# Feed-forward stage of a decoder layer: product banks in rotation, combinations moved ahead of the input splitting, square sums on TensorE, more elementwise work on GpSimd

## The chip, the cores and the metric

The kernel runs on one core of one Trainium2 chip. The metric is the device time of one execution in microseconds (us); smaller is better. TensorE does the matmuls (PE in the profile, its weight loads PEld), VectorE (DVE) and GpSimd (POOL) do elementwise work, ScalarE (ACT) does copies, squares, roots and silu, and SyncE (SP) issues the loads and stores.

## The reference, cut to what matters

One decoder layer: a token-mixing half (projection, attention, a linear recurrence) and then the channel-mixing half, which is all that the change touches:

```
h = _rmsnorm(x, g_pre_ffn) * (1.0 + sc_f) + sh_f
gate, up = jnp.split(jnp.einsum('btd,df->btf', h, w_ffn_in), 2, axis=-1)
f = jnp.einsum('btf,fd->btd', jax.nn.silu(gate) * up, w_ffn_out)
x = x + gt_f * _rmsnorm(f, g_post_ffn)
```

All in float32, with D = 1024, 2816 hidden columns and 2056 tokens (2048 of the prompt and 8 samples).

## The kernel before, in words

The feed-forward stage takes the tokens in three groups G (NGR) of two halves n of 344, 342 and 342 tokens, and the hidden columns in 22 tiles t of 128 (FT). A unit u = 22 G + t is one tile of one group; there are 66. In a unit, gate and up of both halves are made with seven products j = 0 to 6 instead of eight (a 2x2 scheme of Strassen's kind). Product p = 7u + j sums four slices of depth; each slice is three matmuls, high x high, high x low and low x high, because each float32 operand is split into a high part (a copy by ACT in the matmul's own format, c_hi for weights, T_hi for h) and a low part (the remainder, by POOL as c_lo or by DVE or POOL as T_lo). So a product is 12 matmuls of 128 x 342 or 344.

Around the products, for each unit:

- DVE makes sums of the raw weights (`s_add`: s3, s1, s2, s4) and, from the products, the seven combinations `comb`, in this order: c11 (needs product 2), u2 (3), t, c22 and u4 (4), c21 (5), c12 (6). ACT's `first_product` copies product 0 to pu ahead of them. c11 and c12 are gate's halves, c21 and c22 those of up.
- ACT applies silu to each gate half, DVE multiplies by up (`gated`), ACT copies the high part (`high_f`), DVE makes the low part (`low_f`).
- The output weights of the unit are split too: `high_o` on ACT, `low_o` on POOL, in two buffers.
- Every second unit (u even, the units of a pair are u-2 and u-1) PE works off 16 output tiles, 6 matmuls each, between its products (`spots`); DVE adds each to y (`collect`). A tile of the pair's second unit needs that unit's low_f and low_o.

At a turn (the last unit of a group, u = 21 and 43) the next group's h is split beside the products: T_hi on ACT, T_lo and the sums t1 to t4 on DVE, T_lo2 and T_lo4 on POOL. In the first three units of the next group the old group is closed: ACT squares y (`squares`) and applies the gate (`gate`), DVE adds up the squares (`tree`), PE sums over partitions with a matrix of ones (`sum`), ACT takes the root, DVE the reciprocal (`inverse`), then multiplies (`scale`) and adds the residual x (`output`). In the last group this stands at the kernel's end.

Each engine runs its own list in the order written; there is no scheduler. Products use four PSUM banks, A, Dk, B, C, A, B, C for j = 0 to 6, output tiles four (YB) in turn. A product waits until the combination that read its bank before is done; a tile, until its bank was collected.

Of the kernel before, what the change touches and what calls it, by code (L numbers as in the profile page):

```python
# [1851 lines left out]
YB = 4  # L1852
# [4 lines left out]
def ffn(nc, mods, io):  # L1857
# [29 lines left out]
    with ExitStack() as ctx:  # L1887
# [137 lines left out]
        def _(pool):  # L2025
# [12 lines left out]
            def low_t(G, j):  # L2038
# [12 lines left out]
            for u in range(NU4):  # L2051
                turn = group(u) + 1 if u % FT == FT - 1 and u + 1 < NU4 else None
# [17 lines left out]
        def _(pe):  # L2070
            def product(p):
                u, j = p // NPR, p % NPR
                G, W, r = group(u), HW[group(u)], p % NR
# [55 lines left out]
        def _(act):  # L2129
# [66 lines left out]
            def root(G, n):  # L2196
# [17 lines left out]
            for u in range(NU4):  # L2214
                G, t = group(u), u % FT
                turn = G + 1 if t == FT - 1 and u + 1 < NU4 else None
                if u:
# [405 lines left out]
```

## Time and profile before

| what | us |
|---|---|
| median of 3 runs (2884.13 to 2891.91) | 2889.93 |
| the profiled execution's own time | 2890.9 |
| its span | 2888.8 |
| feed-forward stage in the span | about 1346 to 2888.8 |
| PE busy in the span | 2571.6 (89%) |
| DVE, ACT, POOL busy | 2006.8, 1289.4, 1280.2 |

PE is busy nearly all the time, but busy is not full speed: the page also gives the TensorE clock that was granted (PEclk, 1.00 is 2.4 GHz, 0.50 is 1.2 GHz). In the 40 slices of the page PE has nines along each group of the feed-forward stage and dips at the stage's start, at the two turns (about 1816 to 1936 and 2320 to 2440 us) and at the end.

### The profile page before, as it was taken

The numbers are of one execution on the slowest core, as the hardware profiler recorded it, in microseconds if no ns is written. First come the engines' busy times: TensorE is split into PE (matmuls) and PEld (weight loads), VectorE is DVE, ScalarE is ACT, GpSimd is POOL, SyncE is SP. The second block draws the span as 40 slices with busy tenths as digits, with TensorE's granted clock in tenths as the row PEclk, the third lists the DMA queues.
The fourth block names the chain that finished last, engine by engine and source line by source line (L and its number), as shares of the span: only waits on it lengthen the run. The fifth ranks groups of instructions, "written<-read, shape, count | busy, mean of one in ns | idle before, by whom it ended". The sixth has DMA issues, their size and how long they took to land. (4 is left out here: it accounts for less than half of the span.)

```text
span 2888.8 us, 42580 instructions
## 1 busy us (share of the span) xinstructions
PE 2571.6 (89%) x15492; PEld 2394.7 (83%) x15492; DVE 2006.8 (69%) x2686; ACT 1289.4 (45%) x2228; POOL 1280.2 (44%) x741
## 2 busy tenths in 40 slices
PE   5999999758888959996899999779999977999995
PEld 2999999747777747774799999779999977999995
DVE  2597789657767746744677777787777778777776
ACT  3456545347777754453433333343333334333333
POOL 1575567222323211001666556546655654665561
PEclk8999999979999979997999999889999998999997
DMA  5355445253333236964132222134222213322222
GB/s 213 121 176 168 130 142 173 71 135 84 90 98 94 60 99 196 278 184 122 59 127 73 80 67 88 44 103 147 74 81 67 88 44 102 108 74 80 67 74 85
DMA packets 199097, 315.37 MB, mean 109 GB/s; under 512 B 18210, under 2 KB 156194, under 8 KB 189938
## 3 DMA queue, kind: packets, MB, share of 16 engines
q1 hardware_dynamic: 174578, 295.80, 32.4%
q10 hardware_dynamic: 24320, 16.87, 2.2%
q8 instruction: 130, 2.13, 0.3%
q14 instruction: 69, 0.57, 0.1%
HBM read 266.29 MB, written 46.37 MB: 108 GB/s over the span
## 5 line engine op out<-in xcount | busy, mean ns | idle before, releaser
L2030 POOL TENSOR_TENSOR p_c_lo<-p_graw,p_c_hi 128x512 fp32r<-128x512 f32 x198 | 296.4, 1504 | 265.9 <-ACT p_c_hi L2138 265.9
L2030 POOL TENSOR_TENSOR p_c_lo<-ffn_wraw,p_c_hi 128x512 fp32r<-128x512 f32 x198 | 275.6, 1403 | 293.7 <-ACT p_c_hi L2138 293.7
L328 POOL TENSOR_TENSOR p_w_lo<-p_wraw,p_w_hi 128x1024 fp32r<-128x1024 f32 x100 | 295.6, 2966 | 211.9 <-ACT p_w_hi L389 211.7
L2112 PE MATMUL p_y<-p_f_hi,p_o_hi 128*128 128x342 f32 (+1 forms) x1056 | 341.5, 323 | 14.2 <-POOL p_o_lo L2035 14.2
L2112 PE MATMUL p_y<-p_f_lo,p_o_hi 128*128 128x342 f32 (+1 forms) x1056 | 340.0, 322 | 0.0
L2112 PE MATMUL p_y<-p_f_hi,p_o_lo 128*128 128x342 f32 (+1 forms) x1056 | 339.5, 322 | 0.0
L2355 DVE TENSOR_TENSOR p_y<-p_y 128x342 f32<-128x342 f32 (+1 forms) x480 | 234.3, 507 | 99.5 <-PE p_y L2112 99.5
L349 PE MATMUL p_proj<-p_h_hi,p_w_hi 128*128 128x412 f32 (+1 forms) x800 | 285.1, 356 | 15.5 <-POOL p_w_lo L328 15.2
L349 PE MATMUL p_proj<-p_h_lo,p_w_hi 128*128 128x412 f32 (+1 forms) x800 | 280.2, 350 | 0.0
L349 PE MATMUL p_proj<-p_h_hi,p_w_lo 128*128 128x412 f32 (+1 forms) x800 | 280.2, 350 | 0.0
L2138 ACT ACTIVATE p_c_hi<-p_graw 128x512 fp32r<-128x512 f32 x198 | 119.9, 621 | 341.1 <-DVE p_graw L2292 239.8
L2035 POOL TENSOR_TENSOR p_o_lo<-ffn_wraw,p_o_hi 128x1024 fp32r<-128x1024 f32 x66 | 173.2, 2624 | 156.8 <-ACT p_o_hi L2145 156.8
L2338 DVE TENSOR_TENSOR p_f_lo<-p_cg,p_f_hi 128x342 fp32r<-128x342 f32 (+1 forms) x132 | 164.4, 1245 | 103.1 <-ACT p_f_hi L2163 103.1
L2138 ACT ACTIVATE p_c_hi<-ffn_wraw 128x512 fp32r<-128x512 f32 x198 | 120.3, 622 | 249.4 <-DVE ffn_wraw L2292 121.7
L2112 PEld LDWEIGHTS p_y<-p_f_hi,p_o_hi 128*128 128x128 f32 x1056 | 201.4, 191 | 19.4 <-issue 18.9
L2093 PE MATMUL p_b<-p_T_hi,p_c_hi 128*128 128x342 f32 (+1 forms) x528 | 173.7, 329 | 44.0 <-DVE p_cg L2327 42.3
L2112 PEld LDWEIGHTS p_y<-p_f_lo,p_o_hi 128*128 128x128 f32 x1056 | 201.1, 190 | 0.0
L2112 PEld LDWEIGHTS p_y<-p_f_hi,p_o_lo 128*128 128x128 f32 x1056 | 200.9, 190 | 0.0
L2093 PE MATMUL p_c<-p_T_hi,p_c_hi 128*128 128x342 f32 (+1 forms) x528 | 172.0, 326 | 23.3 <-DVE p_cg L2327 12.6
L2093 PE MATMUL p_a<-p_T_hi,p_c_hi 128*128 128x342 f32 (+1 forms) x528 | 171.4, 325 | 19.8 <-DVE p_T_lo L2380 16.5
L2093 PE MATMUL p_b<-p_T_hi,p_c_lo 128*128 128x342 f32 (+1 forms) x528 | 172.4, 327 | 0.0
L2093 PE MATMUL p_b<-p_T_lo,p_c_hi 128*128 128x342 f32 (+1 forms) x528 | 172.0, 326 | 0.0
(313 smaller groups left out, 7098.7 us busy)
## 6 DMA issues: line engine op xcount, KB each, us to landing
p_wraw<-w_in SPq DMA_DIRECT2D x100, 512.0 KB, 4.8
p_graw<-w_ffn SPq DMA_DIRECT2D x33, 1024.0 KB, 5.0
ffn_wraw<-w_ffn SPq DMA_DIRECT2D x65, 512.0 KB, 3.6
ffn_wraw<-w_ffn SPq DMA_DIRECT2D x32, 1024.0 KB, 5.3
p_ada<-w_ada SPq DMA_DIRECT2D x32, 512.0 KB, 4.4
z<-p_zout SPq DMA_DIRECT2D x48, 206.0 KB, 2.8
p_ada_ring<-w_ada SPq DMA_DIRECT2D x4, 2048.0 KB, 21.7
p_mix<-mix SPq DMA_DIRECT2D x16, 512.0 KB, 6.1
```

The lines of the kernel that those rows point to most:

```text
L328: pool.tensor_tensor(w_lo[s][:], wraw[:, s, :], w_hi[s][:].bitcast(F32), ALU.subtract).then_inc(lo_done, 1)
L349: mm = pe.matmul(proj[n % 2][:, 0:W], a[n % RW][:, ks], b[g % 2][:, k, 0:W], start=i == 0, stop=i == 3 * KT - 1)
L2030: pool.tensor_tensor(c_lo[r][:], source(p), c_hi[r][:].bitcast(F32), ALU.subtract).then_inc(S["lo"], 1)
L2035: pool.tensor_tensor(o_lo[u % 2][:], oraw, o_hi[u % 2][:].bitcast(F32), ALU.subtract).then_inc(S["olo"], 1)
L2093: mm = pe.matmul(out[:, 0:W], a[r][:, k, :], b[j][:, k, 0:W], start=i == 0, stop=i == 11)
L2112: mm = pe.matmul(Y[q % YB][:, 0:W], a[s][:, m, :], b[s][:, n, 0:W], start=s == 0 and i == 0, stop=s == 1 and i == 2)
L2138: act.activation(c_hi[p % NR][:], source(p), ACT.Copy).then_inc(S["hi"], 1)
L2338: dve.tensor_tensor(f_lo[u % 2][:, n, 0:W], cg[n][:, 0:W], f_hi[u % 2][:, n, 0:W].bitcast(F32), ALU.subtract).then_inc(S["f"], 1)
L2355: dve.tensor_tensor(to, to, part, ALU.add).then_inc(S["yadd"], 1)
```

## The change: what it does, and the diff

- Products rotate through five banks, Z[p % 5], and output tiles through three (8 in all, as before). Product p now waits for whatever read product p - 5.
- On DVE at the turns c11 stands ahead of T_lo1 and t3, and t2 behind u4. In all units c11 stands ahead of s1.
- `tree` goes: PE sums all eight slices of the squares itself, 8 matmuls with the ones matrix for each half instead of 1. These sums stand at other places, behind products 0 and 3 of the unit (before: 3 and 6).
- POOL takes T_lo6 and, of each group, one of the two `output`s (128 x 2752 in one instruction; half 1, in the last group half 0).
- `high_o(u)` of odd units goes from inside unit u, ahead of `high_f(u, 0)`, to the start of unit u+1, behind `silu(u, 1)`. `low_o` keeps its place on POOL.
- ACT's root and gate of the old group change places: root 0 ahead of gate 0, root 1 in the same unit, gate 1 one unit later.

```diff
-YB = 4
+YB = 3
+ZB = 5
...
-            if u % FT == 1 and u > FT and j in (3, 6):
+            if u % FT == 1 and u > FT and j in (0, 3):
...
         def product(p):
-                out = (A, Dk, B, C, A, B, C)[j]
+                out = Z[p % ZB]
...
-                if j < 4:
-                    wait_comb(pe, u - 1, ("t", "u4", "c21", "c12")[j])
-                if j == 4:
-                    pe.wait_ge(S["p1"], u + 1)
-                if j == 5:
-                    wait_comb(pe, u, "c11")
-                if j == 6:
-                    wait_comb(pe, u, "u2")
+                if p >= ZB:
+                    v, i = (p - ZB) // NPR, (p - ZB) % NPR
+                    if i == 0:
+                        pe.wait_ge(S["p1"], v + 1)
                     else:
+                        wait_comb(pe, v, (None, "u4", "c11", "u2", "t", "c21", "c12")[i])
...
-                    wait_ep(pe, G, f"tree{n}")
-                    mm = pe.matmul(Y[q % YB][:, 0:W], mods["ones"][:], ssum[n][:, 0:W], start=True, stop=True)
+                    pe.wait_ge(S["sq"], 2 * G + n + 1)
+                    for k in range(KT):
+                        mm = pe.matmul(Y[q % YB][:, 0:W], mods["ones"][:], E[n][:, k, 0:W], start=k == 0, stop=k == KT - 1)
...
+            def output(G, n):
+                W = HW[G]
+                wait_ep(pool, G, f"scale{n}")
+                pool.wait_ge(e_in[n], 16 * E_LOADS["x", G])
+                pool.tensor_tensor(E[n][:, :, 0:W], E[n][:, :, 0:W], y[:, :, n, 0:W], ALU.add).then_inc(S["t_pool"], 1)
...
-                if u % 2:
+                if u:
                     low_o(u - 1)
                 low_w(NPR * u + 5)
                 low_w(NPR * u + 6)
+                if u == 0:
+                    low_t(0, 6)
+                if G and t == 2:
+                    output(G - 1, 1)
                 low_w(NPR * (u + 1))
+                if G and t == 0:
+                    low_t(G, 6)
...
-                if u % 2:
-                    low_o(u)
+            low_o(NU4 - 1)
+            output(NGR - 1, 0)
...
                 if u:
                     silu(u - 1, 1)
-                if u % 2:
                     high_o(u - 1)
...
-                if u % 2:
-                    high_o(u)
                 high_f(u, 0)
```

Three places of the order. The first is ACT, units 17 and 18, a plain pair: c_hi is a weight slice's high part, cg a silu, o_hi the output weights' high part, f_hi that of silu(gate) x up. Before:

```order
L2138 ACTIVATE p4_c_hi3<-ffn_wraw0 128x512
L2145 ACTIVATE p4_o_hi1<-ffn_wraw0 128x1024
L2163 ACTIVATE p4_f_hi1<-p4_cg0 128x344
L2138 ACTIVATE p4_c_hi4<-p4_s3 128x512
L2156 ACTIVATE p4_cg1<-p4_cg1 128x344
L2138 ACTIVATE p4_c_hi5<-ffn_wraw0 128x512
L2151 ACTIVATE p4_pu<-p4_a 128x344
```

And now:

```order
L2164 ACTIVATE p4_c_hi3<-ffn_wraw0 128x512
L2189 ACTIVATE p4_f_hi1<-p4_cg0 128x344
L2164 ACTIVATE p4_c_hi4<-p4_s3 128x512
L2182 ACTIVATE p4_cg1<-p4_cg1 128x344
L2171 ACTIVATE p4_o_hi1<-ffn_wraw0 128x1024
L2164 ACTIVATE p4_c_hi5<-ffn_wraw0 128x512
L2177 ACTIVATE p4_pu<-p4_z1 128x344
```

The high part of the output weights moved behind the second silu (cg1).

The second is DVE in unit 21, the first turn, from T_lo0 on: E0 and E1 rows are t1, t3, t2; s3 and ffn_wraw rows are weight sums; cg0, pu, tt, up2 are c11, u2 (u4), t, c22. Before:

```order
L2380 TENSOR_TENSOR p4_T_lo0<-p4_E0,p4_T_hi0 128x4x342
L2363 TENSOR_TENSOR p4_E0<-p4_E1,p4_E0 128x4x342
L2366 TENSOR_TENSOR p4_E1<-p4_E1 128x4x342
L2285 TENSOR_TENSOR p4_s3<-ffn_wraw0 128x512
L2380 TENSOR_TENSOR p4_T_lo1<-p4_E0,p4_T_hi1 128x4x342
L2369 TENSOR_TENSOR p4_E0<-p4_E1,p4_E0 128x4x342
L2288 TENSOR_TENSOR ffn_wraw0<-ffn_wraw0 128x512
L2327 TENSOR_TENSOR p4_cg0<-p4_pu,p4_b 128x344
L2327 TENSOR_TENSOR p4_pu<-p4_pu,p4_c 128x344
```

And now:

```order
L2406 TENSOR_TENSOR p4_T_lo0<-p4_E0,p4_T_hi0 128x4x342
L2389 TENSOR_TENSOR p4_E0<-p4_E1,p4_E0 128x4x342
L2310 TENSOR_TENSOR p4_s3<-ffn_wraw0 128x512
L2353 TENSOR_TENSOR p4_cg0<-p4_pu,p4_z4 128x344
L2406 TENSOR_TENSOR p4_T_lo1<-p4_E0,p4_T_hi1 128x4x342
L2392 TENSOR_TENSOR p4_E1<-p4_E1 128x4x342
L2313 TENSOR_TENSOR ffn_wraw0<-ffn_wraw0 128x512
L2353 TENSOR_TENSOR p4_pu<-p4_pu,p4_z0 128x344
L2353 TENSOR_TENSOR p4_tt<-p4_pu,p4_z1 128x344
L2353 TENSOR_TENSOR p4_up2<-p4_tt,p4_z3 128x344
L2353 TENSOR_TENSOR p4_pu<-p4_pu,p4_z3 128x344
L2395 TENSOR_TENSOR p4_E0<-p4_E1,p4_E0 128x4x342
```

c11 moved up by four rows; u4, the last pu row, stands behind T_lo1 and t3.

The third is POOL in unit 24, as it is now (before, the E1 row was on DVE); E1 with y is the residual of half 1:

```order
L2053 TENSOR_TENSOR p4_o_lo1<-ffn_wraw0,p4_o_hi1 128x1024
L2048 TENSOR_TENSOR p4_c_lo5<-ffn_wraw0,p4_c_hi5 128x512
L2048 TENSOR_TENSOR p4_c_lo0<-ffn_wraw0,p4_c_hi0 128x512
L2066 TENSOR_TENSOR p4_E1<-p4_E1,p4_y 128x2752
L2048 TENSOR_TENSOR p4_c_lo1<-p4_graw1,p4_c_hi1 128x512
L2048 TENSOR_TENSOR p4_c_lo2<-p4_graw1,p4_c_hi2 128x512
```

One instruction of 2752 elements now stands between the weights' low parts.

## Rows read from the trace of the kernel before

**Rows 1.** Stretches: us, then busy (instructions) of PE, PEld, DVE, ACT, POOL; PEclk; DMA

```profile
1420.00:1816.00 396.00, 396.00 (x2514) 395.72 (x2513) 284.06 (x444) 133.09 (x244) 226.81 (x150) 1.00 0.25 83
1816.00:1856.00 40.00, 23.39 (x127) 22.62 (x126) 31.06 (x25) 17.70 (x24) 26.18 (x12) 0.82 0.14 46
1886.00:1936.00 50.00, 32.38 (x160) 31.22 (x159) 44.23 (x46) 24.00 (x41) 23.57 (x13) 0.83 0.42 138
2240.00:2450.00 210.00, 175.13 (x1038) 172.76 (x1037) 164.30 (x206) 82.13 (x133) 112.08 (x66) 0.92 0.25 81
```

**Rows 2.** Timeline of PE at the first turn: start, length, [idle before, released by]

```profile
1833.77 0.63 PE L2093 MATMUL p_b<-p_T_hi,p_c_hi 128*128 128x344 f32 x1 [8.87 <-DVE p_cg L2327]
1841.13 0.39 PE L2093 MATMUL p_a<-p_T_hi,p_c_hi 128*128 128x342 f32 x1 [1.30 <-DVE p_tt L2327]
1853.91 0.62 PE L2112 MATMUL p_y<-p_f_hi,p_o_hi 128*128 128x344 f32 x1 [6.45 <-POOL p_o_lo L2035]
...
1893.19 0.62 PE L2093 MATMUL p_b<-p_T_hi,p_c_hi 128*128 128x342 f32 x1 [4.67 <-DVE p_cg L2327]
...
1911.74 0.62 PE L2093 MATMUL p_c<-p_T_hi,p_c_hi 128*128 128x342 f32 x1 [6.93 <-DVE p_cg L2327]
1927.84 0.62 PE L2093 MATMUL p_b<-p_T_hi,p_c_hi 128*128 128x342 f32 x1 [6.02 <-DVE p_cg L2327]
```

**Rows 3.** Timeline of a plain pair; last row: output weights' low parts, min/median/max ns

```profile
2125.80 1.05 ACT L2145 ACTIVATE p_o_hi<-ffn_wraw 128x1024 fp32r<-128x1024 f32 x1
...
2128.22 0.49 ACT L2156 ACTIVATE p_cg<-p_cg 128x342 f32<-128x342 f32 x1 [0.48 <-DVE p_cg L2327]
...
2129.07 2.66 POOL L2035 TENSOR_TENSOR p_o_lo<-ffn_wraw,p_o_hi 128x1024 fp32r<-128x1024 f32 x1
...
2131.85 0.19 PEld L2112 LDWEIGHTS p_y<-p_f_hi,p_o_hi 128*128 128x128 f32 x1 [0.22 <-issue]
...
L2035 POOL TENSOR_TENSOR p_o_lo<-ffn_wraw,p_o_hi x18: 2402/2534/2675, 1442.1 to 1790.2; 128x1024 fp32r<-128x1024 f32 x18
```

**Rows 4.** Timeline at the first turn: two low parts of h, on POOL and DVE

```profile
1835.99 3.13 POOL L2042 TENSOR_TENSOR p_T_lo<-p_E,p_T_hi 128x1368 fp32r<-128x1368 f32 x1
...
1837.69 2.87 DVE L2380 TENSOR_TENSOR p_T_lo<-p_E,p_T_hi 128x1368 fp32r<-128x1368 f32 x1 [3.44 <-ACT p_T_hi L2176]
```

**Rows 5.** Timeline of DVE in unit 21: the sum t1

```profile
1824.74 2.53 DVE L2363 TENSOR_TENSOR p_E<-p_E 128x1368 f32<-128x1368 f32 x1
```

**Rows 6.** Groups by line, 1800 to 1960 us: busy us, mean ns | idle before

```profile
L2176 ACT ACTIVATE p_T_hi<-p_E 128x1368 fp32r<-128x1368 f32 x7 | 9.3, 1332 | 3.7 <-DVE p_E L2363 3.7
...
L2193 ACT ACTIVATE p_y<-p_y,gate_f 128x344 f32<-128x344 f32 x16 | 7.8, 567 | 0.0
...
L2418 DVE TENSOR_TENSOR p_E<-p_E,p_y 128x1376 f32<-128x1376 f32 x4 | 6.2, 1580 | 0.0
...
L2388 DVE TENSOR_TENSOR p_E<-p_E 128x688 f32<-128x688 f32 x2 | 4.8, 2396 | 0.1
L2397 DVE RECIPROCAL p_rstd<-p_rstd 128x344 f32<-128x344 f32 x2 | 4.6, 2304 | 3.1 <-ACT p_rstd L2202 3.1
...
L2386 DVE TENSOR_TENSOR p_E<-p_E 128x1376 f32<-128x1376 f32 x2 | 3.2, 1582 | 0.0
...
L2392 DVE TENSOR_TENSOR p_ssum<-p_E 128x344 f32<-128x344 f32 x2 | 3.0, 1482 | 0.1
```

**Rows 7.** Timeline of PE at the program's start: float32 matmuls in a row

```profile
34.56 13.90 PE L112 MATMUL p_prow<-p_ada_ring,silu_c 128*9 128x512 f32 x32
```

**Rows 8.** Timeline of DVE at the kernel's end

```profile
2836.11 0.51 DVE L2327 TENSOR_TENSOR p_tt<-p_pu,p_a 128x342 f32<-128x342 f32 x1 [1.36 <-PE p_a L2093]
...
2840.12 0.51 DVE L2327 TENSOR_TENSOR p_cg<-p_pu,p_c 128x342 f32<-128x342 f32 x1
...
2866.32 3.08 DVE L2404 TENSOR_TENSOR p_y<-p_y,p_rstd 128x1368 f32<-128x1368 f32 x2
...
2878.11 3.01 DVE L2415 TENSOR_TENSOR p_E<-p_E,p_y 128x2736 f32<-128x2736 f32 x1
```

More of the change, by code:

```diff
@@ L1912, in ffn @@
         f_lo = [buf(f"f_lo{i}", [P, 2, HM], F32R) for i in range(2)]
-        ssum = [buf(f"ssum{n}", [P, HM]) for n in range(2)]
         rstd = [buf(f"rstd{n}", [P, HM]) for n in range(2)]
-        A, B, C, Dk = bank("a"), bank("b"), bank("c"), bank("d")
+        Z = [bank(f"z{i}") for i in range(ZB)]
         Y = [bank(f"y{i}") for i in range(YB)]
@@ L1954, in wait_tp, with wait_t_low, on_pool, wait_out @@
         def wait_tp(e, G, name):
-            e.wait_ge(S["t_pool"], len(TP) * G + TP[name])
+            e.wait_ge(S["t_pool"], TP[name, G])
         def wait_ep(e, G, name):
-            e.wait_ge(S["ep"], len(EP) * G + EP[name])
+            e.wait_ge(S["ep"], len(EP) * G + (EP if G + 1 < NGR else EP_LAST)[name])
+        def wait_t_low(e, G, j):
+            if j % 2 or not j:
+                wait_td(e, G, f"lo{j}")
+            else:
+                wait_tp(e, G, f"lo{j}")
+        def on_pool(G, n):
+            return (n == 1) == (G + 1 < NGR)
+        def wait_out(e, G, n):
+            if on_pool(G, n):
+                wait_tp(e, G, "out")
+            else:
+                wait_ep(e, G, "out")
+        def summed(e, G, n):
+            e.wait_ge(S["tile"], order.index(("sum", G, n)) + 1)
         def wait_raw(e, u):
@@ L2051, in _ @@
             for u in range(NU4):
-                turn = group(u) + 1 if u % FT == FT - 1 and u + 1 < NU4 else None
-                if u % 2:
+                G, t = group(u), u % FT
+                turn = G + 1 if t == FT - 1 and u + 1 < NU4 else None
+                if u:
                     low_o(u - 1)
@@ L2223, in _ @@
                     high_t(G, 6)
-                if G and t == 1:
-                    squares(G - 1, 1)
-                if G and t == 2:
-                    root(G - 1, 1)
+                if ends is not None:
+                    squares(ends, 1)
                 first_product(u)
@@ L2235, in _ @@
                     high_t(0, 4)
+                if ends is not None:
+                    root(ends, 0)
+                if G and t == 2:
+                    gate(G - 1, 1)
                 high_w(NPR * (u + 1))
@@ L2240, in _ @@
                     high_t(0, 5)
-                if G and t == 1:
-                    gate(G - 1, 0)
+                if ends is not None:
+                    gate(ends, 0)
                 silu(u, 0)
@@ L2251, in _ @@
                     high_t(turn, 3)
-                if G and t == 1:
-                    root(G - 1, 0)
+                if ends is not None:
+                    root(ends, 1)
                 high_w(NPR * (u + 1) + 3)
@@ L2437, in _ @@
                     gated(u - 1, 1)
-                if G and t == 0:
-                    low_t(G, 6)
-                if ends is not None:
-                    tree(ends, 0)
-                if late is not None:
-                    inverse(late, 1)
                 collect(u, 0)
@@ L2446, in _ @@
                     low_f(u - 1, 1)
+                if late is not None:
+                    inverse(late, 1)
                 s_add(u, "s4")
@@ L2457, in _ @@
                 s_add(u + 1, "s3")
+                if ends is not None:
+                    inverse(ends, 0)
+                collect(u, 2)
+                comb(u, "c11")
                 if turn:
                     low_t(turn, 1)
-                    t_add(turn, "t2")
+                    t_add(turn, "t3")
                 if u == 0:
                     low_t(0, 5)
-                if ends is not None:
-                    tree(ends, 1)
-                collect(u, 2)
                 s_add(u + 1, "s1")
-                if late is not None:
-                    output(late, 1)
-                comb(u, "c11")
                 comb(u, "u2")
                 collect(u, 3)
-                if turn:
-                    low_t(turn, 3)
-                if u == 0:
-                    low_t(0, 6)
                 comb(u, "t")
@@ L2478, in _ @@
                 comb(u, "u4")
+                if turn:
+                    t_add(turn, "t2")
                 if ends is not None:
-                    inverse(ends, 0)
+                    scale(ends, 0)
                 collect(u, 4)
                 s_add(u + 1, "s2")
-                if turn:
-                    t_add(turn, "t4")
                 comb(u, "c21")
                 gated(u, 0)
-                if ends is not None:
-                    scale(ends, 0)
+                if turn:
+                    low_t(turn, 3)
                 collect(u, 5)
```

69 lines of the change are left out of this document (28 added, 41 removed).

## The prediction

> **What bounds the kernel now.** I read the windows by stage first. In the middle of a token group PE is busy without a gap: 2514 matmuls in 396.0 us at a granted clock of 1.00, 0.1575 us each [rows 1]. There no other engine's work counts unless it comes late. At the first turn the windows hold 127 matmuls in 40 us and 160 in 50 us; at 0.1575 us they are worth 20.0 and 25.2, so 20.0 + 24.8 = 44.8 us are lost. The second turn holds 1038 in 210 us, worth 163.5: 46.5 lost. These 91 us are what the change can win, besides the stage's start and the tail.
>
> Then I read PE's own timeline for who released it [rows 2]. The six stops of the first turn make 34.2 us. Four end with a half of gate (p_cg: c11 or c12), 26.5 us; one with t, 1.30; one with the output weights' low part, 6.45. The rest of the loss is the clock: the first matmul behind a long stop takes 0.62 us, behind the stop of 1.30 only 0.39. From 1833.77 to 1841.13 - 1.30 = 1839.83 PE did products 5 and 6 of unit 21, 24 matmuls, worth 24 x 0.1575 + 0.16 = 3.9 us, in 6.06: a stop of 4 us or more costs about 2.1 us of low clock (1.2 GHz) behind it.
>
> Last I read a plain pair for what is just in time there [rows 3]. The low part of the output weights ends at 2129.07 + 2.66 = 2131.73, and the weight load of the first tile that needs it comes 0.12 us later, after 0.22 us of idle. So this chain already decides when the pair's tiles go on. Whatever lengthens it is paid in full, in each pair.
>
> **The change part by part.** *Plain pairs.* The high part of the odd unit's output weights (1.05 us) moves on ACT from 2125.80 to behind the second silu, which in the row lasts from 2128.22 to 2128.71 [rows 3]. ACT takes the copy next, where silu's end minus the overlap of 0.09 stands: 2128.62 to 2129.67. POOL starts the low part 0.07 later, at 2129.74 instead of 2129.07. With the shortest duration, 2.40 [rows 3], it ends at 2132.14, 0.41 later than now. With 2.66 it is 0.67. Against that, s1 stands behind c11 now and can let POOL and with it s2 go some 0.2 us earlier, which would carry silu along: 0.15 to 0.2. I take 0.3; both ends are 0 and 0.67. Of 32 pairs that start inside a group or behind a turn's first units 28 are plain (units 22, 44, 24, 46 are walked below): 28 x 0.3 = **+8.4** (0 to +18.8). In odd units product 6 now waits for u4, which needs product 4; DVE needs three combinations of 0.51 [rows 8] for it, 1.5 us, and product 5 lasts 12 x 0.1575 = 1.9; with the signal's 0.1 and the weight load ahead of the product PE loses 0 to 0.1. That lies inside the wait for the low part, at no cost; without that cover, 33 x 0.1 = 3.3.
>
> *Turn, units 21 and 22.* Product 5 no longer waits for c11, so it runs at once; but product 6 now waits for u4. DVE reaches it so: t1 ends at 1824.74 + 2.53 = 1827.27 [rows 5]; T_hi1 on ACT (1.33 [rows 6]) to 1828.65, c11 and s3 in its shadow; then T_lo1 and t3 (1.58 each, the uncontended length of such an add [rows 6]), s1 (0.7), u2, t, c22, u4 (2.1): 1834.5. PE therefore stops 8.0 us where it stopped 8.87, one product further on. Behind u4 DVE and POOL meet. The rows show what then happens: POOL's T_lo2 holds from 1835.99 to 1839.12, and DVE's T_lo3, begun at 1837.69, ends 1.44 us behind that end [rows 4]. DVE waited for the whole of POOL's instruction. The Trainium skill (SBUF — State Buffer, Who interferes with whom) gives the same rule for a DVE instruction with two SBUF inputs against a GpSimd one that reads SBUF: the one that starts first keeps the pair of ports for its whole instruction. The trace agrees, 1.44 us behind the end. For the 2752 elements that the change gives POOL the rule has DVE wait out all of them, as in my sum below; by the longest wait that the rows show, 3.1 us, each turn's second half would cost 2.9 less and the sum give 2922.
>
> With each waiting for the other in turn (in this stretch of the timeline POOL's weight slice takes 1.15 and its T_lo 3.0 once granted, DVE's share 0.4 to 1.44) I walk on: t2 1836.0, s2 1837.65, the gated product 1841.0, T_lo3 1843.6, low_f 1845.1, t4 (behind T_lo4) 1849.55, T_hi5 1850.9, T_lo5 1852.5, c12 1853.0, silu 1853.5, the output weights' high part 1854.5, low part (2.40) 1856.95. Today it ends at 1853.77. The tiles of unit 22 that wait for it start 3.2 us later. Bounds: with no meeting at all 1852.7 (-1.2); one more T_lo in the way 1858.7 (+4.9). Two turns: **+6.4** (-2.4 to +9.8). T_lo6 leaves DVE, where nothing waits for it behind this point; on POOL it is done some 10 us before product 6 of unit 22.
>
> *Turn, units 23 and 24.* DVE loses the trees, 3.2 + 4.8 + 3.0 = 11.0 us, and one residual, 2 x 1.58 = 3.2 [rows 6]. PE gains sums: a float32 pass of 512 columns takes 13.90 / 32 = 0.434 us [rows 7], two passes of 342 columns 0.58, eight slices 4.64, so 2 x (4.64 - 0.58) = 8.1 us per turn. In unit 23 the stop of 4.67 and its low clock go, and the sums come: PE is at product 0 of unit 24 at 1900.9 instead of 1898.8 (times as in the rows, without the 3.2). Products 0 to 3 run; product 4 waits for c12 of unit 23, which I put at 1909.4, behind scale and residual of half 0. That stop shrinks from 6.93 to 0.9. Product 4 ends at 1911.4, tiles follow, three banks' worth, until 1916.0. The fourth needs a bank back, and on DVE its first collect stands behind u4 of unit 24. That is late: silu, low_f and inverse (2.30 [rows 6]) to 1915.95, s4 1916.6, then ACT's weight slice (0.6) and, new at this place, the gate of half 1 (7.8 / 2 = 3.9 [rows 6]) to 1921.1, scale (3.08 [rows 8]) to 1924.2. Now POOL's residual starts, and s3 and c11 pass on DVE, but s1 adds two SBUF inputs and meets it. POOL's lengths give 3.0 for 1368 elements [rows 4] and 2.2 for 1024 once granted, so 6.0 for 2752: to 1930.8. Then s1, u2, t, c22, u4, one collect: the fourth tile starts at 1933.9. The weight slices queued behind the residual on POOL are for unit 25, 20 us later. Today product 5 starts at 1927.84, with that tile done: 1933.9 + 0.94 - 1927.84 = +7.0. If POOL let DVE through, it would be +1.4; if DVE's relief all came to count, the other way (below). Two turns: **+14.0** (+2.8 without the meeting).
>
> *Tail.* Product 4 of the last unit ends at 2836.1 [rows 8], so PE is at the tiles' wait 24 x 0.1575 + 0.47 later, 2840.3. c12 ends at 2840.63 [rows 8]; silu 0.5, high part 1.05, low part 2.40: 2844.6. PE stops 4.3 us where today it doesn't, and restarts at the low clock: 4.3 + 2.1 = +6.4. Behind the tiles squares, gate, root and inverse follow as now, with 2 x 4.64 us of sums for the trees; I put half 0's scale at 2875.7. POOL's residual then holds to 2881.8, the second scale ends at 2884.8, the last residual (0.23 + 3.01 [rows 8]) at 2888.1, now 2881.12: **+7.0** (+3.3 if POOL holds nothing up, +8).
>
> *Start of the stage.* T_lo1 no longer stands behind t3 and comes some 1 us earlier; T_lo6, 3.1 us on POOL [rows 4] behind a weight slice, comes 1.5 later. I estimate **+1** (-2 to +3).
>
> The sum: 8.4 + 6.4 + 14.0 + 7.0 + 1 = +36.8. The profiled execution took 2890.9 us (2888.8 of span and 2.1 around it), 1 us above the median of the runs. 2890.9 + 36.8 = **2928**.
>
> **The rivals.**
> - *POOL's residual holds nothing up.* For it: no row shows an instruction as long as 2752 elements. Against it: 3.13 us were kept whole [rows 4]. The turns fall to 2 x (3.2 + 1.4), the tail to 3.3: 2890.9 + 8.4 + 9.2 + 3.3 + 1 = 2913.
> - *DVE's relief comes to count in full (faster).* DVE gives up 11.0 + 3.2 and T_lo6 (1.6 to 2.4), 16 us in each turn, and 27.8 us of PE's stops there end with DVE [rows 2]. If PE's sums lie in what idle is left, 2 x 16 = 32 us come back against 8.4 + 7 + 1: 2875. It decides at the fourth tile of unit 24: collected by 1917, this rival holds.
> - *Half of that relief* gives back 16 against the same 16.4: 2891, no change.
> - *The chains are longer still.* 0.67 in each plain pair, 3.3 for product 6 uncovered, 4.9 in the first halves: 2928 + 10.4 + 3.3 + 3.4 = 2945.
>
> **How the numbers follow.** I give my forecast 0.42, the residual that holds nothing up 0.19, longer chains 0.12, half the relief 0.11, the full relief 0.16. Most rests on who is late at the fourth tile, which no row of before shows. About 0.3%, 9 us, is what a measurement of this kernel tells from no change. Slower: 0.42 + 0.19 + 0.12 = 0.73; same 0.11; faster 0.16. The forecast's own range is 2912 to 2946, from the bounds of its terms. The range that leaves out 2 in 10 reaches down to the half relief and up to the longer chains: 2886 to 2948.
>
> **What would show it.** Plain pairs: the idle before the tile's weight load grows from 0.22 to about 0.5. Unit 21: PE's stop sits at product 6, released by u4. Unit 22: the tiles start 3 us later against product 2's end, released by POOL. Unit 24: PE stops inside the tiles, some 15 us, while POOL's residual takes 6 us and a weight sum on DVE ends with it. Tail: a stop of 4 us ahead of the last tiles. I am wrong if PE passes the four tiles of unit 24 without a stop, or if POOL's residual and DVE's s1 overlap freely.

## The result, and the profile after

The changed kernel takes 2929.5 us (median of 4 runs, 2927.86 to 2931.97), the kernel before 2890.92 beside it: a ratio of 1.0135, 95% interval 1.0112 to 1.0159. It is slower by about 39 us where 37 were forecast. The profiled execution took 2927.86, its span is 2925.7.

The windows of the profile after (columns as in [rows 1]) show where. The group has 2488 matmuls in the 396 us that held 2514, and in the second stretch, from the turn's second half, PE is idle for 20 of 60 us:

```profile
1420.00:1816.00 396.00, 394.64 (x2488) 391.61 (x2488) 292.21 (x436) 132.70 (x240) 222.06 (x150) 1.00 0.24 82
...
1886.00:1946.00 60.00, 40.07 (x214) 36.00 (x213) 36.93 (x40) 28.23 (x46) 28.56 (x16) 0.86 0.39 123
```

The timeline of PE after, first turn, answers to [rows 2]:

```profile
1838.02 0.62 PE L2118 MATMUL p_z<-p_T_hi,p_c_hi 128*128 128x344 f32 x1 [7.79 <-POOL p_c_lo L2048]
1860.38 0.62 PE L2137 MATMUL p_y<-p_f_hi,p_o_hi 128*128 128x344 f32 x1 [12.34 <-POOL p_o_lo L2053]
...
1916.32 0.40 PE L2118 MATMUL p_z<-p_T_hi,p_c_hi 128*128 128x342 f32 x1 [1.04 <-DVE p_cg L2353]
...
1920.23 0.40 PE L2137 MATMUL p_y<-p_f_hi,p_o_hi 128*128 128x342 f32 x1 [1.31 <-POOL p_o_lo L2053]
...
1940.43 0.65 PE L2137 MATMUL p_y<-p_f_hi,p_o_hi 128*128 128x342 f32 x1 [17.58 <-DVE p_y L2379]
```

The stops of 8.87, 6.45, 4.67, 6.93 and 6.02 have become 7.79, 12.34 and 17.58, beside short ones of 1 us. That of 12.34 is the 6.45 of before grown longer: tiles of unit 22 that wait for the low part of the output weights. That of 17.58 is new in kind: the fourth tile of unit 24 waits for the first collect. What stands behind the first two is seen in the timeline after of POOL and DVE in unit 21 (a weight slice, u4, T_lo4, t4, the output weights' low part):

```profile
1827.12 2.17 POOL L2048 TENSOR_TENSOR p_c_lo<-ffn_wraw,p_c_hi 128x512 fp32r<-128x512 f32 x1 [0.46 <-ACT p_c_hi L2164]
...
1837.37 0.51 DVE L2353 TENSOR_TENSOR p_pu<-p_pu,p_z 128x344 f32<-128x344 f32 x1
...
1848.14 3.34 POOL L2060 TENSOR_TENSOR p_T_lo<-p_E,p_T_hi 128x1368 fp32r<-128x1368 f32 x1
...
1848.48 4.45 DVE L2399 TENSOR_TENSOR p_E<-p_E 128x1368 f32<-128x1368 f32 x1
...
1857.89 2.35 POOL L2053 TENSOR_TENSOR p_o_lo<-ffn_wraw,p_o_hi 128x1024 fp32r<-128x1024 f32 x1 [6.41 <-ACT p_o_hi L2171]
```

What stands ahead of the first collect of unit 24 is seen in the timeline after of ACT, DVE and POOL there (gate of half 1, its scale, POOL's residual, c11, s1, the collects):

```profile
1923.84 3.87 ACT L2219 ACTIVATE p_y<-p_y,gate_f 128x344 f32<-128x344 f32 x8
...
1927.82 3.09 DVE L2419 TENSOR_TENSOR p_y<-p_y,p_rstd 128x1376 f32<-128x1376 f32 x2 [4.60 <-ACT p_y L2219]
...
1930.99 6.36 POOL L2066 TENSOR_TENSOR p_E<-p_E,p_y 128x2752 f32<-128x2752 f32 x1 [5.71 <-DVE p_y L2419]
...
1931.43 0.51 DVE L2353 TENSOR_TENSOR p_cg<-p_pu,p_z 128x342 f32<-128x342 f32 x1
1931.85 6.05 DVE L2313 TENSOR_TENSOR p_graw<-p_graw 128x512 f32<-128x512 f32 x1
...
1939.86 1.35 DVE L2379 COPY p_y<-p_y 128x342 f32<-128x342 f32 x3
```

s1 is a sum of 512 elements that takes 0.68 elsewhere. Here it takes 6.05 and ends at 1937.90, 0.55 behind POOL's residual; c11, which reads one operand from PSUM, passes in 0.51 under the same residual.

A plain pair after, timeline (silu, high part, low part, the tile's weight load), beside [rows 3]:

```profile
2142.53 0.49 ACT L2182 ACTIVATE p_cg<-p_cg 128x342 f32<-128x342 f32 x1 [0.93 <-DVE p_cg L2353]
2142.93 1.05 ACT L2171 ACTIVATE p_o_hi<-ffn_wraw 128x1024 fp32r<-128x1024 f32 x1
...
2144.05 2.40 POOL L2053 TENSOR_TENSOR p_o_lo<-ffn_wraw,p_o_hi 128x1024 fp32r<-128x1024 f32 x1 [0.82 <-ACT p_o_hi L2171]
...
2146.57 0.19 PEld L2137 LDWEIGHTS p_y<-p_f_hi,p_o_hi 128*128 128x128 f32 x1 [0.54 <-issue]
```

The idle ahead of the weight load grew from 0.22 to 0.54. So it did in all plain pairs of the second and third group (0.21 to 0.22 before, but for one of 1.14; 0.52 to 0.56 after); in the first group it went from none to about 0.4. And the tail after, timeline (high part, low part, PE's stop, POOL's residual, DVE's second scale), beside [rows 8]:

```profile
2870.56 1.04 ACT L2171 ACTIVATE p_o_hi<-ffn_wraw 128x1024 fp32r<-128x1024 f32 x1
...
2871.68 2.34 POOL L2053 TENSOR_TENSOR p_o_lo<-ffn_wraw,p_o_hi 128x1024 fp32r<-128x1024 f32 x1 [7.69 <-ACT p_o_hi L2171]
...
2874.17 0.62 PE L2137 MATMUL p_y<-p_f_hi,p_o_hi 128*128 128x342 f32 x1 [4.25 <-POOL p_o_lo L2053]
...
2905.75 5.95 POOL L2066 TENSOR_TENSOR p_E<-p_E,p_y 128x2736 f32<-128x2736 f32 x1 [31.73 <-DVE p_y L2419]
...
2907.91 6.73 DVE L2419 TENSOR_TENSOR p_y<-p_y,p_rstd 128x1368 f32<-128x1368 f32 x2
```

**A ruler for all runs.** ACT copies product 0 of each unit to pu, 66 times, so the starts of these copies cut the stage into units. Timeline of ACT after, the copies of units 3, 21, 23, 25 and 65:

```profile
1442.20 0.46 ACT L2177 ACTIVATE p_pu<-p_z 128x344 f32<-128x344 f32 x1 [0.26 <-PE p_z L2118]
...
1820.78 0.46 ACT L2177 ACTIVATE p_pu<-p_z 128x344 f32<-128x344 f32 x1 [0.26 <-PE p_z L2118]
...
1889.20 0.43 ACT L2177 ACTIVATE p_pu<-p_z 128x342 f32<-128x342 f32 x1
...
1960.40 0.46 ACT L2177 ACTIVATE p_pu<-p_z 128x342 f32<-128x342 f32 x1 [0.25 <-PE p_z L2118]
...
2858.11 0.46 ACT L2177 ACTIVATE p_pu<-p_z 128x342 f32<-128x342 f32 x1 [0.25 <-PE p_z L2118]
```

Between copies, in every profiled run (us; the medians are of all runs of a kernel, and each ratio below is to the kernel before beside it, 2887.76 for e1 to e4, 2889.73 for e5 to e8, 2889.58 for e9 and e10; 3 to 21 are nine plain pairs, 21 to 23 the turn's first half, 23 to 25 its second; the second turn's differ by 1.5 at most):

| kernel | median | 3 to 21 | 21 to 23 | 23 to 25 | 65 to the end |
|---|---|---|---|---|---|
| before | 2890.92 | 374.60 | 65.14 | 65.32 | 60.21 |
| after | 2929.5 | 378.58 | 68.42 | 71.20 | 67.59 |
| e1 residual on DVE | 2922.05 | 378.56 | 67.25 | 67.25 | 67.70 |
| e2 residual in four | 2924.65 | 378.73 | 68.29 | 67.21 | 70.76 |
| e3 gate in unit 23 | 2926.04 | 378.74 | 68.25 | 67.67 | 67.51 |
| e4 high part early | 2903.84 | 375.64 | 63.55 | 71.63 | 61.49 |
| e5 three undone | 2888.13 | 375.52 | 63.57 | 63.09 | 61.38 |
| e6 scale behind collects | 2883.93 | 375.52 | 63.58 | 60.31 | 61.18 |
| e7 before, PE sums | 2883.5 | 374.61 | 65.36 | 62.60 | 60.06 |
| e8 before, banks | 2896.86 | 374.97 | 63.67 | 68.92 | 60.38 |
| e9 e7 + late scale | 2873.86 | 374.70 | 65.50 | 56.99 | 60.48 |
| e10 e9 + low part first | 2866.69 | 374.64 | 60.16 | 58.52 | 60.15 |

The copy of unit 0 itself starts between 1372.0 and 1380.8 in these runs; that spread lies ahead of the stage. From that copy on, the profiled execution of after is 40.5 us longer than that of before. The medians of e1, e2 and e3 alone do not tell their move from none, since their ratios' intervals overlap that of after; what a move is worth is read from the columns.

### The profile page after: what moved, and what is told of

Read it like the earlier page. It is cut to its first block and busy times, and to the rows that moved or that the text cites. A ratio compares the mean times of both kernels' runs of the same rounds, so it can differ in the third digit from the quotient of the medians.

```text
span 2925.7 us, 42722 instructions
## 1 busy us (share of the span) xinstructions
PE 2592.8 (89%) x15576; PEld 2404.8 (82%) x15576; DVE 2016.5 (69%) x2659; ACT 1295.0 (44%) x2228; POOL 1279.6 (44%) x747
## 5 line engine op out<-in xcount | busy, mean ns | idle before, releaser
L2118 PE MATMUL p_z<-p_T_hi,p_c_hi 128*128 128x342 f32 (+1 forms) x1848 | 602.1, 326 | 51.9 <-POOL p_c_lo L2048 18.2
L2118 PE MATMUL p_z<-p_T_hi,p_c_lo 128*128 128x342 f32 (+1 forms) x1848 | 597.6, 323 | 0.0
L2118 PE MATMUL p_z<-p_T_lo,p_c_hi 128*128 128x342 f32 (+1 forms) x1848 | 596.8, 323 | 0.0
L2048 POOL TENSOR_TENSOR p_c_lo<-ffn_wraw,p_c_hi 128x512 fp32r<-128x512 f32 x198 | 284.0, 1446 | 284.0 <-ACT p_c_hi L2164 284.0
L2118 PEld LDWEIGHTS p_z<-p_T_hi,p_c_hi 128*128 128x128 f32 x1848 | 355.5, 192 | 58.2 <-issue 27.6
L2048 POOL TENSOR_TENSOR p_c_lo<-p_graw,p_c_hi 128x512 fp32r<-128x512 f32 x198 | 263.9, 1341 | 265.5 <-ACT p_c_hi L2164 265.5
L2118 PEld LDWEIGHTS p_z<-p_T_lo,p_c_hi 128*128 128x128 f32 x1848 | 354.5, 192 | 0.4
L2118 PEld LDWEIGHTS p_z<-p_T_hi,p_c_lo 128*128 128x128 f32 x1848 | 353.6, 191 | 0.0
L2053 POOL TENSOR_TENSOR p_o_lo<-ffn_wraw,p_o_hi 128x1024 fp32r<-128x1024 f32 x66 | 158.0, 2395 | 209.6 <-ACT p_o_hi L2171 209.6
```

The costliest lines, as they stand in the source:

```text
L2048: pool.tensor_tensor(c_lo[r][:], source(p), c_hi[r][:].bitcast(F32), ALU.subtract).then_inc(S["lo"], 1)
L2053: pool.tensor_tensor(o_lo[u % 2][:], oraw, o_hi[u % 2][:].bitcast(F32), ALU.subtract).then_inc(S["olo"], 1)
L2118: mm = pe.matmul(out[:, 0:W], a[r][:, k, :], b[j][:, k, 0:W], start=i == 0, stop=i == 11)
```

## The experiments

The theory after the result: three delays that add up, each put in by one move. The high part of the output weights behind silu costs each pair and the tail; gate 1 makes scale of half 1 late, and behind it, on the same way to the fourth tile, POOL's residual holds DVE's s1. Rivals: the port holds nothing up, or the delays hide each other, or DVE's relief was never on the path.

**e1, half 1's residual back on DVE at the turns.**

POOL's list first, then that of DVE:

```diff
-                if G and t == 2:
-                    output(G - 1, 1)
...
                 collect(u, 4)
+                if late is not None:
+                    output(late, 1)
...
```

> The changed kernel with the residual of half 1 at both turns taken from POOL and given to DVE, in two halves of 1376 elements, behind the first four collects of the turn's third unit; the tail keeps its residual on POOL. Theory (POOL's residual of 2752 elements keeps DVE out of SBUF pairs for its whole length): s1 in unit 24 took 6.05 us and ended 0.55 us behind POOL's residual; it falls to 0.68 to 0.7, the fourth tile of unit 24 starts 5.4 us earlier (PE's stop there 17.6 to about 12.2), and the 3.1 us that DVE now spends behind the fourth collect lie under 1.9 us of product 5 and three tiles of 0.94. Two turns: 2929.5 - 10.7 = 2919. Rival (the residual only fills a wait that gate 1 makes, DVE is late anyway): s1 goes first but the fourth tile moves by less than 1 us, and DVE's 3.1 us come on top behind it: 2929 to 2936.

2922.05, ratio to before 1.0127 (1.011 to 1.0143). The second half shrank by 3.95 (second turn 4.05), where 5.4 were expected; PE's stop at the fourth tile fell from 17.58 to 13.30, so the rival, with under 1 there, is out. Timeline of DVE and POOL in unit 24:

```profile
1929.50 4.16 DVE L2418 TENSOR_TENSOR p_y<-p_y,p_rstd 128x1376 f32<-128x1376 f32 x2 [4.60 <-ACT p_y L2218]
...
1929.99 2.22 POOL L2049 TENSOR_TENSOR p_c_lo<-p_graw,p_c_hi 128x512 fp32r<-128x512 f32 x1 [3.03 <-ACT p_c_hi L2163]
...
1934.60 0.68 DVE L2312 TENSOR_TENSOR p_graw<-p_graw 128x512 f32<-128x512 f32 x1
```

s1 is down to 0.68, so the residual was what held it. But POOL, no longer waiting for scale, now makes a weight slice beside it, and scale takes 4.16 for 3.09: 1.07 given back in the same way. That the residual holds nothing up is out.

**e2, POOL's residual in four instructions.**

```diff
-                pool.tensor_tensor(E[n][:, :, 0:W], E[n][:, :, 0:W], y[:, :, n, 0:W], ALU.add).then_inc(S["t_pool"], 1)
+                for k in range(0, KT, 2):
+                    ins = pool.tensor_tensor(E[n][:, k:k + 2, 0:W], E[n][:, k:k + 2, 0:W], y[:, k:k + 2, n, 0:W], ALU.add)
+                ins.then_inc(S["t_pool"], 1)
```

> The changed kernel with each of POOL's residuals (both turns and the tail) issued as four instructions of 688 elements in place of one of 2752. Theory (the ports are held for the length of one instruction and handed over at its end): s1 of unit 24 waits for one piece, about 6.36 / 4 = 1.6 us, and takes 2.3 or less in place of 6.05; the fourth tile starts 3.7 us or more earlier; in the tail the second half's scale, which took 6.73 us, meets two pieces at most and falls to 3.1 to 6.3. 2 x 3.7 + 0.5 to 3.6 in the tail: 2929.5 - 9.5 = 2920 (2918 to 2922). Rival (DVE is kept out until POOL has no more SBUF work in its queue, or by what POOL reads in total): s1 still ends with the last piece, time within 2 us of 2929.5.

2924.65, ratio 1.0123 (1.0106 to 1.014), where 2918 to 2922 were expected. Timeline of POOL and DVE, unit 24, then the tail:

```profile
1935.43 7.28 POOL L2067 TENSOR_TENSOR p_E<-p_E,p_y 128x688 f32<-128x688 f32 x4 [5.70 <-DVE p_y L2421]
...
1936.30 1.70 DVE L2315 TENSOR_TENSOR p_graw<-p_graw 128x512 f32<-128x512 f32 x1
...
2902.82 9.06 POOL L2067 TENSOR_TENSOR p_E<-p_E,p_y 128x684 f32<-128x684 f32 x4 [32.07 <-DVE p_y L2421]
...
2904.98 5.42 DVE L2421 TENSOR_TENSOR p_y<-p_y,p_rstd 128x1368 f32<-128x1368 f32 x2
2910.44 1.53 DVE L2430 TENSOR_TENSOR p_y<-p_y,gate_f 128x64 f32<-128x64 f32 x1
```

In the turn DVE waits for one piece: s1 takes 1.70 in place of 6.05 and the second half falls by 4.0, as the theory has it: POOL keeps DVE out for the length of one of its instructions, and DVE gets in between two. The tail went the other way, +3.2: pieces and DVE's instructions alternate, scale and the short product together still take 6.95 (before the split 6.73 and 0.23), and POOL ends 9.06 after its start instead of 5.95. Half 0's store starts that much later, beside half 1's, and the last store lands 10.1 us behind its issue instead of 7.4. That part of the expectation was wrong.

**e3, gate 1 back in unit 23.**

```diff
-                if G and t == 2:
-                    gate(G - 1, 1)
                 high_w(NPR * (u + 1))
...
                 high_w(NPR * (u + 1) + 4)
+                if ends is not None:
+                    gate(ends, 1)
```

> The changed kernel with the gate of half 1 (eight instructions on ACT, 3.87 us) moved from the turn's third unit back to the end of its second unit, where the kernel before has it. Theory (scale of half 1 on DVE waited 4.60 us for that gate, and everything behind it on DVE up to the fourth tile's collect moves with it): the wait goes to 0, and ACT's gate lies in the 5.0 us that ACT sits idle ahead of silu of unit 23 but for some 0.2 us; the fourth tile starts 4.4 us earlier, POOL's residual still lies in front of s1: 2929.5 - 2 x 4.4 = 2920.7. Rival (gate 1 hides behind other late work, c12 of unit 23 or the output weights): ACT's gate delays silu of unit 23 and with it the tiles of unit 24, the fourth tile moves by under 1 us: 2928 to 2933.

2926.04, ratio 1.0136 (1.0119 to 1.0153): alone not told apart from the changed kernel by its time, but the second halves fell by 3.5 each, where 4.4 were expected and the rival had under 1. Timeline of DVE: the wait of 4.60 is gone, scale again meets a weight slice, s1 still waits out the residual:

```profile
1926.63 4.14 DVE L2419 TENSOR_TENSOR p_y<-p_y,p_rstd 128x1376 f32<-128x1376 f32 x2
...
1931.71 6.04 DVE L2313 TENSOR_TENSOR p_graw<-p_graw 128x512 f32<-128x512 f32 x1
```

**e4, the high part early again.**

```diff
                     silu(u - 1, 1)
+                if u % 2:
                     high_o(u - 1)
...
+                if u % 2:
+                    high_o(u)
                 high_f(u, 0)
...
```

> The changed kernel with one edit undone: the high part of the odd units' output weights stands on ACT again in the unit itself, ahead of high_f of half 0, and no longer behind silu of half 1 in the next unit. Theory (this copy lengthens the chain silu, high part, low part, first tile): a pair of units inside a group takes 42.11 us now and 41.68 before; it goes back to 41.7, so 27 x 0.43 = 11.6 us; in the tail PE's stop of 4.25 us and the 2.1 us of low clock behind it go, 6.3; in unit 22 the low part starts behind POOL's T_lo4, some 6 us earlier, but the fourth tile there waits for DVE, worth 1.5 to 3.5 a turn: 2929.5 - 11.6 - 6.3 - 5 = 2906.6. Rival (the pairs lose their 0.43 us because product 6 of odd units now waits for u4, or because c11 stands ahead of s1): the pairs stay above 42.0, only tail and turns move, 2918 to 2924.

2903.84, ratio 1.0055 (1.0038 to 1.0072), 26 us back from one move. Timeline of PEld in a plain pair, then of PE at the first tiles of unit 22 that wait:

```profile
2139.41 0.19 PEld L2137 LDWEIGHTS p_y<-p_f_hi,p_o_hi 128*128 128x128 f32 x1 [0.19 <-issue]
...
1854.40 0.62 PE L2137 MATMUL p_y<-p_f_hi,p_o_hi 128*128 128x344 f32 x1 [7.15 <-POOL p_o_lo L2053]
```

The idle of 0.54 is 0.19, the stop of 12.34 is 7.15. A pair of the first group goes from 42.06 to 41.74 (375.64 / 9; before 41.62; the expectation's 42.11 and 41.68 are pairs of the later groups), so the rival that blames u4 or s1 is left with 0.1. Over the three groups the pairs give 9.6. The tail gives 6.1. The first half of each turn gives 4.9, more than expected, and is now shorter than before the change, by 1.6 at the first turn and 0.9 at the second.

**e5, all three undone.** The edits of e1, e3 and e4 together.

> The edits of the three single experiments together, on the changed kernel: half 1's residual at the turns on DVE behind the first four collects, gate of half 1 in unit 23, the odd units' high part of the output weights early. Theory (each lies on the same chain to the fourth tile of unit 24 or on another one, so they add up): from the run with the high part early, 2903.8, s1 gives 5.4 and the wait for gate 1 gives 4.6 per turn, less once the 1.05 us by which scale then meets a weight slice on POOL (4.15 in place of 3.09, seen in both single runs): 8.9 a turn, 2903.8 - 17.8 = 2886. Rival (with one of them gone another chain is late, c12 of unit 23 or the output weights): the second counts for nothing, 2895 to 2897.

2888.13, ratio 0.9993 (0.9982 to 1.0003). Second half 71.63 to 63.09, 8.5 where 8.9 were expected (second turn 7.0): the delays add up. These three moves make the loss; all else that the change does comes to nothing in sum, gains and losses together.

**e6, scale and residual of half 1 behind the collects.** On top of e5:

```diff
                 s_add(u, "s4")
-                if late is not None:
-                    scale(late, 1)
...
                 collect(u, 4)
-                if late is not None:
-                    output(late, 1)
+                if late is not None:
+                    scale(late, 1)
...
                     if d % FT == 0:
+                        if G and (n, m) == (1, 0):
+                            output(G - 1, 1)
```

> As e5, but in the turn's third unit the scale of half 1 stands behind the first four collects and the residual of half 1 directly ahead of the ninth collect, the first that overwrites half 1. Theory (PE stops at the fourth tile because all of half 1's epilogue stands ahead of the first collect on DVE; any order that collects first frees PE): without scale and residual the first collect comes at about 1921.4 on the clock of the run with the high part early, where it is 1933.6 to 1934.1, 12.5 us earlier in each turn, and the scale and the residual lie under product 5, product 6 and six tiles: 2903.8 - 25 = 2879 (2875 to 2883). Rival (DVE's work is only moved; the same stop comes back at the eighth or the twelfth tile): 2886 to 2892, as e5 or above.

2883.93, ratio 0.9981 (0.9969 to 0.9992), between the theory's range and the rival's. The second half falls to 60.3, not to the 59 expected: the fourth tile still stops PE 6.51 us, since u4 stands ahead of the first collect and three tile banks end there. Timeline of PE:

```profile
1928.09 0.65 PE L2136 MATMUL p_y<-p_f_hi,p_o_hi 128*128 128x342 f32 x1 [6.51 <-DVE p_y L2382]
```

**e7, PE sums alone, on the kernel before.**

```diff
-                    mm = pe.matmul(Y[q % YB][:, 0:W], mods["ones"][:], ssum[n][:, 0:W], start=True, stop=True)
+                    pe.wait_ge(S["sq"], 2 * G + n + 1)
+                    for k in range(KT):
+                        mm = pe.matmul(Y[q % YB][:, 0:W], mods["ones"][:], E[n][:, k, 0:W], start=k == 0, stop=k == KT - 1)
...
-                if ends is not None:
-                    tree(ends, 0)
...
-                if ends is not None:
-                    tree(ends, 1)
...
```

> The kernel before with one part of the change alone: the trees on DVE are gone, PE sums eight slices of the squares for each half at the spots of before (behind products 3 and 6 of the turn's second unit and at the end). Theory A (DVE's relief of 11.0 us a turn comes to count): PE's three stops in units 23 and 24, 17.6 us and their low clock, shrink by about 11, PE pays 8.1 for the sums: 3 us a turn faster, 2888 - 6 + 0.5 in the tail = 2882. Theory B (the relief falls where DVE waits anyway): the sums are paid in full, 2888 + 16 = 2904. Half of it: about 2893.

2883.5, ratio 0.998 (0.9971 to 0.999): theory A. Timeline of PE, the sums of half 0, then the second half:

```profile
1882.63 4.79 PE L2117 MATMUL p_y<-p_E,ones 128*128 128x344 f32 x16
...
1906.05 0.40 PE L2091 MATMUL p_c<-p_T_hi,p_c_hi 128*128 128x342 f32 x1 [2.71 <-DVE p_cg L2326]
1909.30 0.62 PE L2091 MATMUL p_a<-p_T_hi,p_c_hi 128*128 128x342 f32 x1 [0.24 <-ACT p_pu L2150]
...
1922.18 0.63 PE L2091 MATMUL p_b<-p_T_hi,p_c_hi 128*128 128x342 f32 x1 [6.47 <-DVE p_cg L2326]
```

4.67 and 6.93 of [rows 2] became one stop of 2.71, 6.02 became 6.47, and the half is 2.7 shorter (second turn 2.8) after PE's longer sums are paid. These are as long as the prediction worked out: the 8 matmuls of a half show as 16 records 0.29 us apart, 4.6 us, or 8.1 more a turn than before. So stops and low clock together shrank by 2.7 + 8.1 = 10.8, almost all of the 11.0 that DVE was rid of.

**e8, the banks alone, on the kernel before.**

```diff
-YB = 4
+YB = 3
+ZB = 5
...
-                out = (A, Dk, B, C, A, B, C)[j]
+                out = Z[p % ZB]
...
```

> The kernel before with one part of the change alone: five rotating product banks and three tile banks. Theory (banks were short only at the turns, and there the order of DVE decides): plain pairs stay at 41.7 us but for 0 to 0.1 for product 6, which waits for u4; in unit 21 PE's stop moves from product 5 to product 6 and ends later, but unit 22 waits for the output weights as before, so nothing is lost or won there; in unit 24 the fourth tile lacks a bank until u4 and one collect, some 3.4 us later than product 5 starts now: 2888 + 6.8 + 1 = 2896 (2890 to 2899). Rival (the banks free PE from the c11 wait of 8.87 us): a gain of 2 x 4 or more, 2880 or less.

2896.86, ratio 1.0027 (1.0017 to 1.0038). Second half +3.6, by a stop at the fourth tile, as expected; first half -1.5 (second turn -0.8), which was expected at nothing; pairs +0.04. The stage's start (copy of unit 0 to that of unit 3) is 69.06 long, 67.14 before and 70.21 in the changed kernel.

**e9 and e10, towards a version that beats both.** e7 with e6's order on DVE (inverse behind s4, too); then, in e10, also

```diff
                 if turn:
+                    low_o(u)
                     low_t(turn, 4)
...
+                    collect(u, 2)
                     low_t(G, 6)
...
```

> The kernel before with PE sums as in e7 and, as in e6, the half-1 epilogue of a turn moved back on DVE: inverse behind s4, scale behind the first four collects, residual directly ahead of the ninth. Theory (what DVE does ahead of c11 and of the first collects in the turn's third unit is what PE waits for): in e7 PE still stops 6.47 us for c11 of unit 24, with 4.19 of scale and 3.08 of residual ahead of it; both go, PE comes to c11 without a stop of note and the low clock behind it (2.1) goes too. 7.5 a turn: 2883.5 - 15 = 2868 (2866 to 2874). With four tile banks the scale (3.1) lies under the fourth tile, product 5 and four tiles. Rival (the stop comes back at the tiles, as 6.5 us of it stayed in e6): 2875 to 2884.

> As e9, and in the turn's first half POOL makes the low part of unit 21's output weights ahead of T_lo4 instead of behind it and a weight slice, and DVE takes the first three collects of unit 22 ahead of T_lo6, low_f, s4, s3. Theory (the tiles of unit 22 wait for POOL's queue, 6.44 us in e7, and behind that for DVE's collects at once): the low part ends some 4.6 us earlier, T_lo4 so much later, which product 4 does not need before eight products and tiles have passed; 3.5 to 4.5 us a turn and, where the stop falls under 4 us, some of its low clock: e9 minus 8. Rival (T_lo4 and T_lo5 later make c12, silu and low_f of unit 21 late, and the ninth tile of unit 22 takes the stop): within 2 us of e9.

e9: 2873.86, ratio 0.9939 (0.9925 to 0.9952). The second half fell by 5.6 (second turn 5.3), not 7.5: PE's stop at c11 is gone, but 2.25 us of it came back at the tiles, timeline of PE in e9:

```profile
1933.54 0.43 PE L2110 MATMUL p_y<-p_f_hi,p_o_hi 128*128 128x342 f32 x1 [2.25 <-DVE p_y L2354]
```

e10: 2866.69, ratio 0.992 (0.9906 to 0.9933), faster than both kernels and 7 below e9, where 8 were expected. The first half fell by 5.3 (second turn 2.7) and 1.5 of that was lost again in the second. Timeline of PE in e10, first turn: the tiles' stop of 6.45 is 0.91, and the one for c12 behind it is 2.34:

```profile
1846.48 0.42 PE L2111 MATMUL p_y<-p_f_hi,p_o_hi 128*128 128x344 f32 x1 [0.91 <-DVE p_f_lo L2338]
1851.42 0.40 PE L2092 MATMUL p_c<-p_T_hi,p_c_hi 128*128 128x342 f32 x1 [2.34 <-DVE p_cg L2327]
```

## Why the prediction was right, step by step

- *Plain pairs*: the step held. The idle before the weight load went to 0.54 (about 0.5 was named). The term was small: 0.3 was put on a pair and 3.98 / 9 = 0.44 came in the first group; e4 gives 0.33 of it to the high part, e8 0.04 to product 6.
- *Units 21 and 22*: +3.2 forecast, +3.3 and +4.0 measured, and PE's stop sits at product 6 (7.79; 8.0 was worked out). The profile names a weight slice for that stop, but the slice ended at 1829.29; u4 ended at 1837.88, 0.14 ahead of PE. The walk held link by link: with the 3.4 us by which the stage was behind at unit 21 (copies 1817.36 and 1820.78) it has t4 end at 1852.95, the low part at 1860.35; they ended at 1852.93 and 1860.24, and t4, a sum of 1.58, took 4.45 beside POOL's T_lo4. What the prediction left open is whose the 3.2 are: its bounds put them all on such meetings, but in e4, where t4 still takes 4.44, the half is 4.9 shorter. The new place of the high part carries that much alone, and the other edits gain 1.6 (0.9 at the second turn). What the half would be without the meetings no run shows.
- *Units 23 and 24*: the walk put the fourth tile at 1933.9; with 3.2 of the first half and the same 3.4 that is 1940.5, and it came at 1940.43. The links held as well: gate of half 1, scale and residual were to end at 1927.7, 1930.8 and 1937.4, and ended at 1927.71, 1930.91 and 1937.35. The loss was 5.9 and 6.3 for 7.0; where the rest went was not followed up. The meeting held for all 2752 elements, so the case of a wait of 3.1 at most is out. The Trainium skill (SBUF — State Buffer, Who interferes with whom) has a DVE instruction with one SBUF input pass beside GpSimd and one with two wait; the trace agrees, 0.51 for c11 and 6.05 for s1.
- *DVE's relief in full*: not a fiction. In e7, where the trees alone go, 10.8 of their 11.0 us a turn come back. What that rival had wrong is that PE's sums would lie in idle: they are paid with 8.1, so 2.7 a turn is left. In the changed kernel the fourth tile then waits out the gate and POOL's residual, and the relief is gone.
- *Tail*: +7.0 forecast, +7.4 measured. e4 gives 6.1 to the high part (6.4 was worked out); what is left, 1.3, is what POOL's residual and the sums cost net of what DVE is rid of, the trees and one residual; the parts were not run apart.
- *Start of the stage*: mis-sized. +1 was an estimate, 70.21 - 67.14 = 3.1 came (0.4 of it the pair's); the banks alone bring 1.9 (e8). Some of it is chance: the same stretch takes 68.7 in e5 and 70.2 in e6, which do not differ there. How the rest comes about was not followed up.

The turns and the tail came out by the mechanism that was forecast. That the sum fits so closely is partly luck: pairs and start cost about 4 more and the second halves 2 less than forecast, and the profiled stage began 3.6 us earlier than that of before, which is not of the change.

## What to carry to other kernels

A copy of 1 us cost some 26 us, because it was moved behind a late link of a chain that tiles wait for: about 10 in the pairs, where the chain was already just in time, 10 at the two turns and 6 in the tail. Look for the idle of 0.2 us ahead of a load before moving anything onto such a chain, but do not take its absence for room: the pairs of the first group had none and lost as much. Work given from DVE to POOL can still hold DVE up: under a residual of 6.36 us on POOL a sum on DVE with two inputs in SBUF took 6.05 instead of 0.68. Split, it lets the waiter in sooner, but where POOL's own end is waited for the pieces make that later. And at a turn, put what frees PE (combinations, collects) ahead of the old group's epilogue: the same instructions in another order were worth 10 us (e7 to e9).

## What was not expected of the hardware

A stop of 2.70 us on PE is followed by different clocks. In e9 the next matmul takes 0.40 and the clock is low only for a stretch later; in e10, at the same place behind the same stop, the first takes 0.62 and the clock stays at 0.50 (1.2 GHz) for 5.6 us. Windows of e9, then of e10 (columns as in [rows 1]):

```profile
1915.00:1918.00 3.00, 2.85 (x12) 2.41 (x12) 0.52 (x1) 2.97 (x6) 1.28 (x1) 0.68 0.98 390
1918.00:1919.50 1.50, 1.26 (x4) 1.29 (x5) 0.99 (x2) 0.47 (x2) 0.00 (x0) 0.50 1.07 379
1919.50:1921.00 1.50, 1.50 (x11) 1.50 (x11) 1.50 (x2) 1.27 (x3) 0.57 (x1) 1.00 0.90 300
```

```profile
1902.40:1904.00 1.60, 1.60 (x6) 1.60 (x7) 0.52 (x1) 1.58 (x3) 0.64 (x1) 0.50 0.98 399
1904.00:1906.00 2.00, 2.00 (x9) 2.00 (x8) 0.10 (x1) 1.86 (x4) 0.64 (x1) 0.50 1.02 391
1906.00:1908.00 2.00, 2.00 (x9) 2.00 (x8) 2.00 (x3) 0.89 (x2) 0.18 (x1) 0.50 1.06 363
```

So the prediction's 2.1 us of low clock behind a stop of 4 us or more is not the whole rule: a shorter stop can cost some too, and the same stop not always the same. What decides it stays open.
